# Hybrid conv and sparse-attention layer on 8 cores: first weights on ScalarE's queue, half steps of K between the logits, query units among the ReLUs

### Which function is being tuned?

```python
xn = rms_norm(x, norm_pre_g)                  # x: 1024 x 1024, float32
(h, b_gate, c_gate, z_conv, q, k, v, z_attn, q_idx, k_idx, w_idx) = split(xn @ w_in)
y_conv = b_gate * conv3_causal(c_gate * h) * silu(z_conv)
q, k, q_idx, k_idx = (rope_partial(a) for a in (q, k, q_idx, k_idx))
# indexer: 4 heads of 64
score = sum_h w_idx[t, h] * relu(q_idx[t, h] . k_idx[s])
sel = top_k(where(admissible, score, -inf), 256)   # 256 keys for each row
o = softmax attention of 8 heads x 64 on the selected keys
y = concat([y_conv, o * silu(z_attn)]) @ w_out
out = x + rms_norm(y, norm_post_g)
```

### What does the change do?

- The first weights (`first_w`) are issued by ScalarE's queue and hold 128 columns of K's third block too; the other 128 columns come with `first_b`. The separate `third_early` load is gone.
- In the first step of the contraction, three blocks of K are computed on x's first half and then on its second; before it was two blocks on both halves and then the third.
- A half step of K's fourth block stands ahead of logits 2 to 7 each; before logits 2 and 3 had none, and 4 and 5 stood together.
- ScalarE rounds units 5 and 6 behind ReLUs 3 and 5; before both came behind the last ReLU. The `fourth` loads are issued earlier, and so is unit 4; one split of the index key on GpSimd (`ki_rest`) moves behind a weight split.
- At the end VectorE multiplies in PSUM, and the last 256 columns are scaled by ScalarE and added to x by GpSimd.
- All inputs lie in one DRAM tensor, in the order of `LOAD_ORDER`.

```diff
-GAIN_A, X_A, KI_A, W_A = parts(KB, HALF, HD, FIRST)
-X_B, KI_B, W_B = parts(HALF, 3 * HD, FIRST)
+GAIN_A, X_A, KI_A = parts(KB, HALF, HD)
+X_B, KI_B, W_B = parts(HALF, 3 * HD, FIRST + P)
...
-                sp.dma_start(first_a[:, 0:W_A.start], t_in["first_a"]).then_inc(first_loaded[0], 16)
-                sp.dma_start(first_a[:, W_A], t_in["first_w"]).then_inc(S["first_w_loaded"], 16)
+                sp.dma_start(first_a[:], t_in["first_a"]).then_inc(first_loaded[0], 16)
                 sp.dma_start(first_b[:, X_B], t_in["x_first"]).then_inc(first_loaded[1], 16)
-                sp.dma_start(unit_raw(2)[:, EARLY], t_in["third_early"]).then_inc(early_loaded, 16)
                 sp.dma_start(first_b[:, X_B.stop:], t_in["first_b"]).then_inc(first_loaded[2], 16)
...
+                for n in (2, 3):
+                    sp.dma_start(unit_raw(n)[:, FOURTH], t_in["fourth"][n - 2]).then_inc(second_loaded[n], 16)
                 sp.wait_ge(S["ki_sum"], 2)
...
-                for n in (2, 3):
-                    sp.dma_start(unit_raw(n)[:, FOURTH], t_in["fourth"][n - 2]).then_inc(second_loaded[n], 16)
+                load_unit(4)
...
-                w_hi = [whi[:, 0, cb * P:(cb + 1) * P] for cb in range(2)]
-                w_lo = [wlo[:, 0, cb * P:(cb + 1) * P] for cb in range(2)]
+                w_hi = [whi[:, 0, cb * P:(cb + 1) * P] for cb in range(2)] + [third_w(0)[1]]
+                w_lo = [wlo[:, 0, cb * P:(cb + 1) * P] for cb in range(2)] + [third_w(0)[2]]
...
-                for cb in range(2):
+                for cb in range(3):
+                    if cb == 2:
+                        pe.wait_ge(S["early_hi"], 1)
                     mm(k_bank(cb, n), w_hi[cb], xh[:, 0, cols], start=True, stop=False)
...
-            k_second(0, 2)
...
             logits(1)
-            pe.wait_ge(S["k_raw"], 3)
-            logits(2)
-            logits(3)
             pe.wait_ge(S["rbc_ready"], 2)
             pe.wait_ge(S["r_built"], 2)
             mm(pb[7][:, 0:OWN], ones[:], r_diag[:], start=True, stop=True).then_inc(S["r_psum"], 1)
             k_second(0, 3, (0,))
-            logits(4)
-            logits(5)
+            pe.wait_ge(S["k_raw"], 3)
+            logits(2)
             k_second(0, 3, (1,))
-            logits(6)
-            k_second(1, 3, (0,))
-            logits(7)
-            k_second(1, 3, (1,))
-            for k in (2, 3):
-                k_second(k, 3)
+            logits(3)
+            for j in range(4, len(LOGITS)):
+                half_step = j - 2
+                k_second(half_step // 2, 3, (half_step % 2,))
+                logits(j)
+            k_second(3, 3)
...
+            nc.scalar.dma_start(first_w0[:], t_in["first_w"]).then_inc(S["first_w_loaded"], 16)
             nc.scalar.preload_act_table(ACT.Sqrt)
...
-            for j in range(1, len(LOGITS)):
+            for j in range(len(LOGITS)):
                 relu(j)
+                if j == 0:
+                    round_unit(4)
                 if j == 1:
-                    round_unit(4)
-                if j == 3:
                     act.wait_ge(S["r_psum"], 1)
                     A(rb[:], pb[7][:, 0:OWN], ACT.Copy).then_inc(S["r_ready"], 1)
-            for n in (5, 6):
-                round_unit(n)
+                if j == 3:
+                    round_unit(5)
+                if j == 5:
+                    round_unit(6)
...
+            A(oS[:, LAST_COLS], out_psum(2), ACT.Copy, scale=rstdo[:]).then_inc(S["last_scaled"], 1)
...
+            g.tensor_tensor(oS[:, LAST_COLS], oS[:, LAST_COLS], xr[:, LAST_COLS], ALU.add).then_inc(S["last_ready"], 1)
...
-                V.tensor_tensor(oS[:, cols], out_psum(part), gP[:, cols], ALU.mult).then_inc(S["out_scaled"], 1)
+                V.tensor_tensor(out_psum(part), out_psum(part), gP[:, cols], ALU.mult).then_inc(S["out_scaled"], 1)
...
+    memory = nc.dram_tensor("inputs", (sum(sizes),), F32, kind="ExternalInput").ap()
```

More of the change, by code:

```diff
@@ L86 @@
 HALVES = 3
-EARLY = slice(0, 2 * P)
 FIRST_X = slice(0, 2 * P)
@@ L96, in parts @@
     return [slice(a, b) for a, b in zip(at, at[1:])]
-GAIN_A, X_A, KI_A, W_A = parts(KB, HALF, HD, FIRST)
-X_B, KI_B, W_B = parts(HALF, 3 * HD, FIRST)
+GAIN_A, X_A, KI_A = parts(KB, HALF, HD)
+X_B, KI_B, W_B = parts(HALF, 3 * HD, FIRST + P)
 IQ_HALVES = parts(KB // 2 * IQC, KB // 2 * IQC)
 IQ_TABLES = parts(KB * IQC, KB, RH, RH)[1:]
+LOAD_ORDER = ("first_a", "first_w", "x_first", "first_b", "x_second", "first_rest", "xT", "w_ki", "x_rows", "w_iq", "w_iq_tables", "third_rest", "third",
+              "fourth", "rot", "admit", "own_T", "taps", "units", "post_gains")
 KI_PARTS = (slice(0, 1), slice(1, 4), slice(4, 8))
@@ L145 @@
 OUT_PARTS = ((0, slice(0, HALF)), (1, slice(HALF, HALF + 2 * P)), (5, slice(HALF + 2 * P, DM)))
+LAST_COLS = OUT_PARTS[-1][1]
 LOGITS = [(h, n) for h in range(IH) for n in range(2)]
@@ L201, in build @@
         junk_high, _, _ = place("junk_high", [P, SEQ], BF16, o_kd)
-        first_a, _, e = place("first_a", [P, W_A.stop], F32, o_key)
+        first_a, _, e = place("first_a", [P, KI_A.stop], F32, o_key)
         first_b, _, e = place("first_b", [P, W_B.stop], F32, e)
@@ L205, in build @@
         gain = first_a[:, GAIN_A]
+        first_w0, _, _ = place("first_w0", [P, FIRST + P], F32, o_rbc)
         kt, _, _ = place("kt", [P, SEQ], I32, o_kd)
@@ L280, in build @@
         pb = [banks[:, b, :] for b in range(8)]
-        names = """ki_tables_loaded tables_loaded xg_loaded xo_loaded adm_loaded adm2_loaded taps_loaded xr_loaded gP_loaded
+        names = """ki_tables_loaded tables_loaded conv_loaded xo_loaded adm_loaded adm2_loaded residual_loaded
             wi_first ramp first_w_loaded ki_swapped stored consts_ready ident_ready x_hi x_lo wi_hi wi_lo iqw_hi iqw_lo
@@ L288, in build @@
             r_built r_psum r_ready h_ready u_ready conv_step tz_ready gated y_conv s_psum s_masked p_ready t_psum
-            t_hi t_lo p_inv ga_scaled o_psum o_other o_step o_summed y_attn gzT_psum yc_hi yc_lo ya_hi ya_lo out_unit out_psum out_sq out_step out_std out_scaled out_ready""".split()
+            t_hi t_lo p_inv ga_scaled o_psum o_other o_step o_summed y_attn gzT_psum yc_hi yc_lo ya_hi ya_lo out_unit out_psum out_sq out_step out_std out_scaled out_ready last_scaled last_ready""".split()
         S = {n: sem(n) for n in names}
@@ L295, in build @@
         ki_w_loaded = sem("ki_w_loaded")
-        early_loaded = sem("early_loaded")
         iq_w_loaded = [sem(f"iq_w_loaded{a}") for a in range(2)]
@@ L329, in first_w, with third_w @@
         def first_w(a):
-            raw = (first_a[:, W_A], first_b[:, W_B])[a]
+            raw = (first_w0[:], first_b[:, W_B])[a][:, 0:FIRST]
             return raw, whi[:, 0, a * FIRST:(a + 1) * FIRST], wlo[:, 0, a * FIRST:(a + 1) * FIRST]
+        def third_w(a):
+            raw = (first_w0[:], first_b[:, W_B])[a][:, FIRST:FIRST + P]
+            return raw, unit_hi(2)[:, a * P:(a + 1) * P], unit_lo(2)[:, a * P:(a + 1) * P]
         def iq_raw(a):
@@ L481, in _ @@
                 sp.dma_start(ks[RH:ROT, :], kk[0:RH, :]).then_inc(S["ki_swapped"], 16)
-                for n in (2, 3):
-                    sp.dma_start(unit_raw(n)[:, FOURTH], t_in["fourth"][n - 2]).then_inc(second_loaded[n], 16)
+                load_unit(4)
                 sp.wait_ge(S["iq_psum"], 1)
                 sp.dma_start(adm[:], t_in["admit"]).then_inc(S["adm_loaded"], 16)
-                load_unit(4)
                 load_unit(5)
@@ L507, in _ @@
                     sp.dma_start(table[ROT:P, :], t_in["rot"][a][ROT:P, :]).then_inc(S["tables_loaded"], 16)
-                sp.dma_start(xg[:], t_in["own_T"]).then_inc(S["xg_loaded"], 16)
-                sp.dma_start(taps[:], t_in["taps"]).then_inc(S["taps_loaded"], 16)
+                sp.dma_start(taps[:], t_in["taps"]).then_inc(S["conv_loaded"], 16)
+                sp.dma_start(xg[:], t_in["own_T"]).then_inc(S["conv_loaded"], 16)
                 gather_k(0)
@@ L530, in _ @@
                         sp.wait_ge(S["own_psum"], 6)
-                        sp.dma_start(xr[:], t_in["x_rows"][SEQ - P:SEQ, :]).then_inc(S["xr_loaded"], 16)
+                        sp.dma_start(xr[:], t_in["x_rows"][SEQ - P:SEQ, :]).then_inc(S["residual_loaded"], 16)
                     if kind == "gP":
-                        sp.dma_start(gP[:], t_in["post_gains"].to_broadcast((P, DM))).then_inc(S["gP_loaded"], 16)
+                        sp.dma_start(gP[:], t_in["post_gains"].to_broadcast((P, DM))).then_inc(S["residual_loaded"], 16)
                 sp.wait_ge(S["out_ready"], 1)
@@ L553, in split_unit @@
                 g.tensor_tensor(unit_lo(n), unit_raw(n), unit_hi(n).bitcast(F32), ALU.subtract).then_inc(S["w_lo"], 1)
-            pool.wait_ge(S["early_hi"], 1)
-            g.tensor_tensor(unit_lo(2)[:, EARLY], unit_raw(2)[:, EARLY], unit_hi(2)[:, EARLY].bitcast(F32), ALU.subtract).then_inc(S["early_lo"], 1)
+            for a in range(2):
+                raw, hi, lo = third_w(a)
```

(76 more changed lines are left out.)

### Where does the old version spend its time?

The page is one execution under the profiler, slowest core; times in us unless marked ns, Lnnn a source line. Parts: engine busy times, 40 slices in busy tenths (PEclk is TensorE's granted clock), DMA queues, the critical chain, the costliest instruction groups (busy, mean ns, idle before and its releaser), DMA issues.

```text
span 186.9 us, 2864 instructions; the slowest of 8 cores (185.9 to 186.9 us)
## 1 busy us (share of the span) xinstructions
PE 178.8 (96%) x970; PEld 151.3 (81%) x970; DVE 127.3 (68%) x321; ACT 127.8 (68%) x227; POOL 115.9 (62%) x72
## 2 busy tenths in 40 slices
PE   7799999999989999999999999999999999999980
PEld 7588888898768888888888888999878878889960
DVE  1455832369878988778898978915367888696453
ACT  4377775475587678876687787249638889998460
POOL 2222200070792968899949999539993787899900
PEclk9999999999999999999999999999999999999999
DMA  5999999958992555648657069995546564691003
GB/s 126 261 335 328 341 348 295 363 166 211 305 250 70 162 174 153 166 73 274 184 89 250 1 170 297 328 309 193 159 146 235 196 204 168 232 334 75 0 4 112
DMA packets 13871, 37.79 MB, mean 202 GB/s; under 512 B 1808, under 2 KB 4496, under 8 KB 13856
## 3 DMA queue, kind: packets, MB, share of 16 engines
q1 hardware_dynamic: 13712, 37.34, 64.5%
q10 hardware_dynamic: 144, 0.26, 0.4%
HBM read 34.39 MB, written 0.52 MB: 187 GB/s over the span
## 4 chain that ended last, share of the span: by engine, by line
PE 90%; DMA 3%; ACT 2%; DVE 1%; issue 1%; SPq 0%; DVEq 0%; ACTq 0%
PE banks L642 20%; PE banks L644 20%; PE banks L643 20%; PE banks L775 8%; PE banks L947 4%; PE banks L932 4%; PE banks L921 3%; DMA first_b<-x_first 3%; PE banks L730 1%; PE banks L729 1%; PE banks L719 1%; PE banks L715 1%; PE banks L713 1%; PE banks L796 1%; PE banks L797 1%; ACT banks L1065 1%
## 5 line engine op out<-in xcount | busy, mean ns | idle before, releaser
L553 POOL TENSOR_TENSOR wlo<-wraw,whi 128x1024 fp32r<-128x1024 f32 x18 | 43.0, 2401 | 18.2 <-ACT whi L986 18.2
L642 PE MATMUL banks<-whi,xh 128*128 128x512 f32 x72 | 28.1, 391 | 0.0
L644 PE MATMUL banks<-whi,xl 128*128 128x512 f32 x72 | 28.0, 390 | 0.0
L643 PE MATMUL banks<-wlo,xh 128*128 128x512 f32 x72 | 28.0, 389 | 0.0
L986 ACT ACTIVATE whi<-wraw 128x1024 fp32r<-128x1024 f32 x20 | 20.8, 1052 | 6.5 <-DMA wraw<-units 6.5
L553 POOL TENSOR_TENSOR more_lo<-more_raw,more_hi 128x1024 fp32r<-128x1024 f32 x9 | 21.4, 2394 | 5.2 <-ACT more_hi L986 5.2
L642 PE MATMUL banks<-xh,whi 128*128 128x512 f32 x52 | 20.5, 395 | 0.0
L643 PE MATMUL banks<-xl,whi 128*128 128x512 f32 x52 | 20.3, 390 | 0.0
L644 PE MATMUL banks<-xh,wlo 128*128 128x512 f32 x52 | 20.3, 390 | 0.0
L1107 ACT ACTIVATE junk_low<-key,cand 128x512 bf16<-128x512 f32 (+1 forms) x16 | 13.3, 829 | 6.7 <-DVE cand L1351 4.9
L1107 ACT ACTIVATE junk_high<-key,cand 128x512 bf16<-128x512 int16 (+1 forms) x16 | 12.3, 770 | 5.6 <-DVE cand L1351 4.2
(11 more groups left out here) (237 smaller groups left out, 469.3 us busy)
## 6 DMA issues: line engine op xcount, KB each, us to landing
wraw<-units SPq DMA_DIRECT2D x24, 512.0 KB, 5.1
more_raw<-units SPq DMA_DIRECT2D x9, 512.0 KB, 5.3
rows<-x_rows SPq DMA_DIRECT2D x8, 512.0 KB, 16.2
xraw<-xT SPq DMA_DIRECT2D x6, 512.0 KB, 11.1
whi_raw<-units SPq DMA_DIRECT2D x4, 512.0 KB, 6.7
adm<-admit SPq DMA_DIRECT2D x2, 512.0 KB, 5.1
iqraw<-w_iq_tables SPq DMA_DIRECT2D x1, 532.0 KB, 19.5
iqraw<-w_iq SPq DMA_DIRECT2D x1, 520.0 KB, 17.5
```

The lines of the kernel that those rows point to most:

```text
L553: g.tensor_tensor(unit_lo(n), unit_raw(n), unit_hi(n).bitcast(F32), ALU.subtract).then_inc(S["w_lo"], 1)
L642: mm(acc, lh, rh, start=first, stop=False)
L643: mm(acc, lh, rl_, start=False, stop=False)
L644: return mm(acc, ll, rh, start=False, stop=last)
```

### How fast was the old version?

| | before |
|---|---|
| time, median of 3 (lowest, highest) | 188.78 us (188.71, 188.97) |
| the profiled execution, time | 188.74 us |
| its span on the slowest core | 186.9 us (cores 185.9 to 186.9) |
| TensorE busy | 178.8 us, 96% |
| VectorE, ScalarE, GpSimd busy | 127.3, 127.8, 115.9 us |
| TensorE's granted clock, cores | 0.992 to 0.999 |
| HBM read | 34.39 MB |

### What happened to the run time?

The kernel now needs 2.5% more time.

| | before | after |
|---|---|---|
| time, median | 188.78 us (188.70 to 189.30, 5 runs) | 193.70 us (193.39 to 194.19, 5 runs) |
| ratio, 95% interval | | 1.0254 (1.0234 to 1.0275) |
| profiled execution, time / span of the slowest core | 188.74 / 186.9 us | 193.84 / 192.1 us |
| spans of the cores | 185.9 to 186.9 us | 187.1 to 192.1 us |

The kernel became 4.9 us slower. The page of the changed kernel, of its slowest core (core 2): span, TensorE's busy time, the clock that was granted in 40 slices, and the chain that ended last.

The account below looks back on a forecast made before the run. TensorE was taken to bound the kernel, 178.8 of 186.9 us busy. The start's 0.9 us gain would nearly all become a wait for unit 7, net +0.1 us, the end 0: 188.7 us, range 188.0 to 189.4.

Parts of the forecast that it names:

- The start would gain 0.9 us.: First step's wait for x's second half: three matmuls moved ahead save 0.69 us; in all 0.9 us, 0.5 to 1.3.
- The one contiguous input tensor: Input loads: with the two queues it might bring x_first 0.6 us earlier, moving logits and search along, for 188.0 us.
- The half steps and the earlier rounding remove the 0.61 us wait.: Logits: half steps of K before every logit and units 5 and 6 rounded among ReLUs remove the wait at 54.77.
- The last addition, and the search with it, come later.: Last head's addition, which the search follows: at 59.2 against 58.71 us, 0.4 to 0.5 us later.
- TensorE loses its gain in a new wait for unit 7.: V's start: unit 7's split ends at 70.7, TensorE arrives 1.5 us earlier; sum 1.0 minus start's gain, +0.1 us.
- "Behind it everything moves together.": After the wait for unit 7: all later work shifts together, with no further term in the sum.
- The end costs nothing, give or take 0.2 us.: Output stage: VectorE's last 256 columns go through ScalarE then GpSimd in about the same time: 0, give or take 0.2.

### Why was the prediction wrong?

It said 188.7 us, no change, with a range to 189.4; measured were 193.70 us, 4.9 us more than before.

**The main cause** is double. With only the reordered middle (logits, ReLUs, rounding) in the old kernel the time rose from 188.52 to 190.98 us; with only the middle put back in the changed kernel it was 190.70 us. The first half is a 2.0 us wait of TensorE, on every core, for GpSimd's split of weight unit 7, which V's first matmul needs: V starts 0.9 us later than before for it, and on some cores TensorE's clock stands at 1.2 GHz for some 3 us behind it, another 1.5 us. The second half is the first load, `first_a` (292 KB, with x's first half), which lands up to 2.5 us late when the first weights are issued from a second queue at the same time, on some cores followed by matmuls at half the pace.

**The start would gain 0.9 us.** This step failed, and it is the larger miss. It counted three matmuls moved into the wait for x's second half (0.69 us) and x's second half coming earlier. That gain is real where nothing else goes wrong: with the middle put back alone, the two cores with the first load in time and the fast pitch started V 1.0 and 0.7 us earlier. But the wait was read on one core, the slowest, where it was 0.96 us; of the eight only five had it, with 0.4 to 1.0 us. And the prediction never asked whether `first_a` itself stays in time when the first weights travel beside it instead of behind it. The issues and landings (KB, us from issue to landing) of core 2, of the kernel before:

```profile
first_a<-first_a SPq DMA_DIRECT2D x1, 292.0 KB, 3.2
...
first_a<-first_w SPq DMA_DIRECT2D x1, 128.0 KB, 3.1
```

and of the changed one:

```profile
first_a<-inputs SPq DMA_DIRECT2D x1, 292.0 KB, 5.8
...
first_w<-inputs ACTq DMA_DIRECT2D x1, 192.0 KB, 5.9
```

Issued 0.01 us apart, they land 0.2 us apart, at 6.5 and 6.6 us. With the weights behind `first_a` in one queue, and nothing else changed, core 2 shows:

```profile
first_a<-inputs SPq DMA_DIRECT2D x1, 292.0 KB, 3.4
...
first_w<-inputs SPq DMA_DIRECT2D x1, 192.0 KB, 3.1
```

Issued at 0.72 and 1.18, they land at 4.1 and 4.3 us. So it is not only that the first load now lands when both have come: the same 484 KB are there 2.3 us earlier from one queue. With two queues the delay differs from core to core, too: in the changed kernel `first_a` took 3.3 to 5.8 us, and 2.7 to 4.1 us with one. Why two queues delay both is not shown. (The Trainium skill, "DMA: Bandwidth & Descriptors", section "Issuing engines are not separate DMA queues", says that DMAs of different issuing engines run on the same 16 DMA engines and interleave, and that a second issuer saves only the sequencer's issue time; this case's traces agree, with 0.2 us between the two landings on seven of the changed kernel's eight cores and 0.45 us of issue saved, 0.73 instead of 1.18.) Moving that one line back took 2.2 us off the changed kernel (191.51 us), and brought the kernel with the middle put back from a ratio of 1.0119 to the kernel before to 1.0024. It also issues x's second half 0.45 us later, which no run separates. The one contiguous input tensor, named as a chance for earlier loads, did not help: with tensors of their own the kernel took 192.89 us.

**The half steps and the earlier rounding remove the 0.61 us wait.** Right: no core of the changed kernel has it.

**The last addition, and the search with it, come later.** Right in mechanism and direction. In absolute time 0.4 to 0.5 us were expected with a start gain of 0.9, and so 1.4 with none; with the reordered middle alone in the old kernel, and so no start gain, the last addition came 1.1 us later in the mean of the cores (on core 1, 59.64 against 58.57 us).

**TensorE loses its gain in a new wait for unit 7.** Right. Without a start gain its sum has V start 1.0 us later; with the reordered middle alone it was 0.87 us, behind a wait of 2.0 us. That the loss comes with this wait and not with the late search as such was shown by rounding unit 7 ahead of the search: a ratio to the kernel before of 1.0033 instead of 1.0135 (189.43 and 190.98 us), though the search starts just as late in both. Shorter waits for later units, 0.8 to 1.3 us together, came in its place.

**"Behind it everything moves together."** This step failed. It took the wait for lost time alone. Of eight cores of the changed kernel four had their granted clock at 0.50 for some 3 us soon after the wait, and they needed 117.5 to 117.8 us from V's start to the end where the others needed 115.9 to 116.2. Since the time is that of the slowest core, these 1.5 us are paid whenever one late core is among them: 0.9 and 1.5 make nearly all of the 2.5 us that the reordered middle alone costs.

**The end costs nothing, give or take 0.2 us.** Nearly right: it gained a little. From the last matmul's start to the end of the span core 2 takes 5.6 us (186.52 to 192.1), against 5.8 (181.09 to 186.9) on the slowest core before; in the mean of the eight cores it is 5.4 against 5.7 us.

**The range.** It rested on the start gaining between 0.5 and 1.3 us. No term for a loss there was in it, though `first_a` opens every chain, and though the warm-up matmuls (on a tile of ones, ahead of the first real ones) that need no load end at about 4.4 us, while it was used from 3.57 to 4.57 us on the eight cores before: there was nothing to spare.

### What carries over to other kernels?

Put what is needed second behind the load that opens the kernel, in the same queue: here a second queue saved 0.45 us of issue, and the first load took up to 5.8 us instead of at most 4.1. When a change makes the busiest engine arrive earlier, look up who hands over the next data and what that hand-over hangs on (here a weight unit rounded between the steps of a search that had not moved), and move the hand-over with it. And count an idle stretch of TensorE not only for its length: behind 2 us of it, four of the changed kernel's eight cores paid 1.5 us more, and in a kernel on all cores the slowest one is the time.

### What did the runs show of the hardware?

- A wait of 2.0 us, after tens of microseconds of unbroken matmuls, was followed by a granted clock of 0.50 for some 3 us on cores 0, 2, 3 and 7 of the changed kernel, and by none of it on core 1, with the same wait to 0.02 us. Which cores it hits differs between the kernels (0, 2 and 3 with the reordered middle alone); of the 32 cores of the four kernels with this wait it hit 14.
- The first real matmuls can run at 0.43 us instead of 0.23, with or without a wait between them and the warm-up matmuls. In the eight kernels, 44 cores had no such wait over 0.03 us, and none of them had more than four matmuls at 0.43 us. 20 cores waited 0.26 to 2.1 us for the first load: 12 had five to twelve such matmuls, 0.2 us lost on each (the shortest wait, 0.26 us, was followed by ten), and 8 had one or none, core 0 of the changed kernel (1.3 us of wait) among them. What decides between the two was not settled.
- The granted clock reads 1.00 in these first stretches, with one exception: with the middle put back in the changed kernel, core 4 had eight matmuls at 0.43 us from about 7.8 us on, and the record has 0.50 there. Everywhere else at the start the slow pitch shows in the distance between starts alone.
